# A token's two expert rows summed by TensorE, and four modulation chunks moved from the end of the first expert layer into the even output product

**Profile.** The page is one execution under the profiler, slowest core; times in us unless marked ns, Lnnn a source line. Parts: engine busy times, 40 slices in busy tenths (PEclk is TensorE's granted clock), DMA queues, the critical chain, the costliest instruction groups (busy, mean ns, idle before and its releaser), DMA issues.

```text
span 2448.3 us, 35722 instructions
## 1 busy us (share of the span) xinstructions
PE 2328.7 (95%) x13970; PEld 1693.3 (69%) x13970; DVE 1188.2 (49%) x2716; ACT 477.9 (20%) x1082; POOL 601.6 (25%) x390
## 2 busy tenths in 40 slices
PE   6999999899977898998899999999999999999999
PEld 3785744534323465333588888999998888899996
DVE  2467632411004444232446887645654688764553
ACT  2123231211112322211201122022210112202220
POOL 3111100100002001000130006537843000663793
PEclk9999999999997999999999999999999999999999
DMA  8513388689997418999744333445454443344543
GB/s 279 148 35 121 124 327 306 234 305 375 378 393 286 164 63 297 358 380 383 273 142 138 138 138 139 172 160 165 155 184 151 138 138 138 138 173 138 173 164 112
DMA packets 293559, 503.22 MB, mean 206 GB/s; under 512 B 22896, under 2 KB 115312, under 8 KB 293392
## 3 DMA queue, kind: packets, MB, share of 16 engines
q1 hardware_dynamic: 282880, 476.48, 55.4%
q0 software_dynamic: 3840, 13.24, 1.7%
q10 hardware_dynamic: 6672, 11.21, 1.2%
HBM read 490.81 MB, written 10.09 MB: 205 GB/s over the span
## 4 chain that ended last, share of the span: by engine, by line
PE 84%; DVE 4%; DMA 4%; SPq 4%; issue 1%; DVEq 1%; ACT 1%; ACTq 0%; POOLq 0%; POOL 0%
PE bank L3548 22%; PE bank L3572 16%; PE bank L3567 5%; PE bank L2213 4%; PE bank L1280 3%; PE bank L727 3%; PE bank L2784 2%; PE bank L2935 2%; SPq L585 2%; DMA ring<-in_ada_w 2%; PE bank L761 2%; PE bank L291 2%; PE bank L1311 2%; SPq L1159 1%; PE bank L2993 1%
## 5 line engine op out<-in xcount | busy, mean ns | idle before, releaser
L3548 PE MATMUL bank<-hT,ring 128*128 128x256 f32 x2048 | 452.9, 380 | 0.0
L3548 PEld LDWEIGHTS bank<-hT,ring 128*128 128x128 f32 x2048 | 384.5, 190 | 52.6 <-issue 2.7
L4062 DVE SCALAR_TENSOR_TENSOR y_conf<-y_glu,s_cw,y_conf 128x256 f32<-128x256 f32 x480 | 194.9, 478 | 0.8
L4432 POOL TENSOR_TENSOR y_sacc<-y_cx,s_sw 128x512 f32<-128x512 f32 x24 | 32.7, 1364 | 469.2 <-DVE y_conf L4062 466.1
L3572 PE MATMUL bank<-hT,ring 128*128 128x128 f32 x1056 | 125.4, 275 | 0.0
L3572 PEld LDWEIGHTS bank<-hT,ring 128*128 128x128 f32 x1056 | 121.8, 192 | 0.1
L943 DVE TENSOR_TENSOR hidA<-sgT,bank 128x256 f32<-128x256 f32 x16 | 6.7, 421 | 193.9 <-ACT sgT L888 87.1
L291 PE MATMUL bank<-ring,silu_c 128*32 128x512 f32 x384 | 55.5, 702 | 36.4 <-DMA ring<-in_ada_w 31.2
L3572 PE MATMUL bank<-hT,y_qkv 128*128 128x128 f32 x736 | 85.8, 275 | 0.0
L3572 PEld LDWEIGHTS bank<-hT,y_qkv 128*128 128x128 f32 x736 | 84.0, 192 | 0.0
L1627 POOL IOTA r_prio<- 128x16 f32 x2 | 0.3, 152 | 336.2 <-DVEq L139 336.2
(11 more groups left out here) (770 smaller groups left out, 4511.8 us busy)
## 6 DMA issues: line engine op xcount, KB each, us to landing
extra<-in_exp_w SPq DMA_DIRECT2D x72, 1024.0 KB, 12.9
ring<-in_exp_w SPq DMA_DIRECT2D x72, 1024.0 KB, 13.6
ring<-in_ada_w SPq DMA_DIRECT2D x24, 2048.0 KB, 10.6
ring<-in_w_in SPq DMA_DIRECT2D x24, 2048.0 KB, 7.6
ring<-in_w_up SPq DMA_DIRECT2D x44, 1024.0 KB, 6.9
ring<-in_w_in SPq DMA_DIRECT2D x32, 1024.0 KB, 7.6
spare<-in_exp_w SPq DMA_DIRECT2D x24, 1024.0 KB, 12.9
h_tok<-in_exp_w SPq DMA_DIRECT2D x18, 1024.0 KB, 13.0
```

Of the source, the lines that this page charges most:

```text
L3548: mm = pe.matmul(b, w[:, k, j * P:(j + 1) * P], moving(k), start=(k == 0), stop=(k == KT - 1))
L4062: ins = dve.scalar_tensor_tensor(conf[:, f, :], src, cw[:, f, k:k + 1], conf[:, f, :], ALU.mult, ALU.add)
```

**Old kernel.**

| | us |
|---|---|
| time, median of 3 | 2450.55 (2449.39 to 2451.02) |
| the profiled execution: its time | 2450.02 |
| its span | 2448.3 |
| even output product, 342 to 435 | 93.0, PE busy 88.5, granted clock 1.00, DMA 294 GB/s |
| experts of layer 0, the part that waits for weights, 640 to 739 | 99.0, PE busy 84.5, DMA 387 GB/s |
| from the last expert product to the odd mixer, 739 to 781 | 42.0, PE busy 23.7, DVE busy 29.1, granted clock 0.72, DMA 374 GB/s |

**Reference program.**

```python
mod_lat = (silu_c @ ada_w[l] + ada_b[l])[:, None, :]
sh1, sc1, g1, sh2, sc2, g2 = jnp.split(mod_lat, 6, axis=-1)   # chunks 0,1 | 2,3 | 4,5 | 6,7 | 8,9 | 10,11
...
h = modulate(x, norm_ffn_g[l], sh2, sc2)                       # rms_norm(x, g) * (1 + scale) + shift
for e in range(N_EXPERTS):
    y = y + comb[:, e:e + 1] * ((jax.nn.silu(h @ w1[e]) * (h @ w3[e])) @ w2[e])   # two weights per token are not zero
x = x + g2 * y
```

**Change tried.** VectorE writes the routing weights of each tile onto diagonals (128x128, two per tile) while it waits for the last experts. TensorE multiplies a diagonal with a tile of gathered rows, so that both rows of a token are weighed and summed in a PSUM bank. VectorE then needs one multiplication by the gate and one addition per tile. The four modulation chunks leave the expert layer, so that the ring goes to the odd mixer's weights at once, and go into `project_even`, which now makes all twelve. Each tile has two PSUM banks of its own.

```diff
@@ def moe
-            later = Modulation([(1, c) for c in LATER], [extra[1][:, b * COLS:(b + 1) * COLS] for b in range(4)],
-                               all_gates, [2, 3], [4, 5, 6, 7])
-            later.stream(0, len(LATER))
...
             def turn_banks(i):
-                return bank[2 * (i % 2)], bank[2 * (i % 2) + 1]
+                return bank[2 * i], bank[2 * i + 1]
+
+            diag = extra[1][:, 0:2 * nt * P].rearrange("p (c m s) -> p c m s", c=2, m=nt)
...
                     turn_hidden(p, N_EXP - 1)
                     down(p, N_EXP - 1)
-                pe.wait_ge(ye_ready, n * parts[N_EXP] + 2)
-                for f in range(len(LATER) + 1):
-                    if f < len(LATER):
-                        later.product(pe, f)
-                    if f:
-                        later.add_up(pe, f - 1, [0])
-                fill(pe, bank[0], 8)
+                    pe.wait_ge(ye_ready, p * parts[N_EXP] + (parts[N_EXP] + 2))
+                    for c in range(2):
+                        for i in range(nt):
+                            pe.wait_ge(yg_landed[i], p * 32 + (16 * c + 16))
+                            for a in range(2):
+                                mm = pe.matmul(turn_banks(i)[a][:, :], diag[:, c, i, :], yg(i, c)[:, a * COLS:(a + 1) * COLS],
+                                               start=(c == 0), stop=(c == 1))
+                            if c:
+                                mm.then_inc(yg_summed, 1)
+                pe.wait_ge(yg_added, n * nt + 3)
+                fill(pe, bank[0], 12)
...
-                def add_row(i, c):
-                    row = yg(i, c)
+                def weights_on_diagonals():
+                    for c in range(2):
+                        for i in range(nt):
+                            ins = dve.tensor_scalar(diag[:, c, i, :], ident[:, :], wgt_of[:, i, c:c + 1], None, ALU.mult)
+                    return ins
+
+                def add_sums(i):
+                    row = yg(i, 0)
                     m = tiles[i]
-                    dve.scalar_tensor_tensor(row, row, wgt_of[:, i, c:c + 1], gateb[:, 1, int(m < CT), :], ALU.mult, ALU.mult)
+                    for a in range(2):
+                        cols = slice(a * COLS, (a + 1) * COLS)
+                        dve.tensor_tensor(row[:, cols], turn_banks(i)[a][:, :], gateb[:, 1, int(m < CT), cols], ALU.mult)
                     dve.drain()
                     return dve.tensor_tensor(x[:, m, :], row, x[:, m, :], ALU.add)
...
+                    weights_on_diagonals()
                     multiply(p, N_EXP - 1)
                     for i in range(nt):
-                        dve.wait_ge(yg_landed[i], p * 32 + 16)
-                        add_row(i, 0)
-                    for i in range(nt):
-                        dve.wait_ge(yg_landed[i], p * 32 + 32)
-                        add_row(i, 1).then_inc(yg_added, 1)
+                        dve.wait_ge(yg_summed, p * nt + (i + 1))
+                        add_sums(i).then_inc(yg_added, 1)
                         dve.drain()
...
@@ def project_even
-            at = [1, 2, 3, 4, 5, 7, 9, 11]
-            second = Modulation([(1, c) for c in (0, 1, 2, 3, 4, 5, 10, 11)],
+            at = [1, 2, 3, 4, 5, 6, 7, 9, 10, 11, 12, 13]
+            second = Modulation([(1, c) for c in (0, 1, 2, 3, 6, 7, 8, 9, 4, 5, 10, 11)],
                                 [part[:, b, :] for b in range(4)], gates, [4, 5], [6, 7])
...
-            second.stream(3, 8)
+            second.stream(3, 12)
```

More of the change, by code:

```diff
@@ L60 @@
 FIXED = 3
-LATER = [6, 7, 8, 9]
 EXTRA = 3
@@ L509, in modulated, with moe @@
             st.end()
-    def moe(l, tiles, gateb, extra, extra_free, all_gates):
+    def moe(l, tiles, gateb, extra, extra_free):
         widths = WIDTHS[l]
@@ L626, in moe @@
             yg_landed = [sem(f"yg_landed{m}_") for m in range(nt)]
-            yg_added = sem("yg_added")
+            yg_summed, yg_added = sem("yg_summed"), sem("yg_added")
             ring_free = signal(f"ring_free{l}")
@@ L681, in moe @@
                 used_at[chunks[0] - RING + j] = (ring_free, 1)
-            later = Modulation([(1, c) for c in LATER], [extra[1][:, b * COLS:(b + 1) * COLS] for b in range(4)],
-                               all_gates, [2, 3], [4, 5, 6, 7])
-            later.stream(0, len(LATER))
-            f1, a1, b1, r1, k1 = bank_full.n, act_out.n, bank_free_act.n, rows_scaled.n, mix_kept.n
+            f1, a1, r1 = bank_full.n, act_out.n, rows_scaled.n
             def mods(m, k):
@@ L779, in _ @@
                 with pe.Fori(0, n) as p:
+                    pe.wait_ge(yg_added, p * nt + nt)
                     pe.wait_ge(picks_ready, p + 1)
@@ L907, in _ @@
                 load_root(act)
-                later.copy(act, 0)
                 for i in range(nt):
-                    later.copy(act, i + 1) if i < 3 else None
                     act.wait_ge(yg_added, n * nt + (i + 1))
@@ L920, in _ @@
                         scale, shift = mods(m, k)
-                        ins = act.activation(hT[:, k, i * P:(i + 1) * P], turn_banks(i)[0][:, k * P:(k + 1) * P],
-                                             ACT.Identity, scale=scale, bias=shift)
-                    ins.then_inc(bank_free_act.sem, 1)
+                        act.activation(hT[:, k, i * P:(i + 1) * P], turn_banks(i)[0][:, k * P:(k + 1) * P],
+                                       ACT.Identity, scale=scale, bias=shift)
             @st.vector
@@ L1053, in high_rows @@
                         scale, shift = mods(tiles[i], k)
-                        ins = dve.tensor_scalar(hT[:, k, i * P:(i + 1) * P], turn_banks(i)[1][:, (k - 4) * P:(k - 3) * P],
-                                                scale, shift, ALU.mult, ALU.add)
-                    ins.then_inc(mix_kept.sem, 1)
+                        dve.tensor_scalar(hT[:, k, i * P:(i + 1) * P], turn_banks(i)[1][:, (k - 4) * P:(k - 3) * P],
+                                          scale, shift, ALU.mult, ALU.add)
                 for i in range(nt):
                     scale_rows(i)
-                    if i == 1:
-                        for f in range(len(LATER)):
-                            later.keep(dve, f, [0])
                     if i:
@@ L1067, in moe, with moe_summed @@
             act_out.n += 2 * nt
-            bank_free_act.n += nt
             rows_scaled.n += nt
-            mix_kept.n += nt
             st.end()
-    def moe_summed(l, tiles, gateb, extra, extra_free, all_gates):
+    def moe_summed(l, tiles, gateb, extra, extra_free):
         widths = WIDTHS[l]
@@ L4473, in first_layer @@
             modulated(modc[l], 1, tiles)
-        (moe, moe_summed)[l](l, tiles, gates[l], extra, extra_free[0], gates)
+        (moe, moe_summed)[l](l, tiles, gates[l], extra, extra_free[0])
     def chunk_buffers(mem, l):
```

**Predicted.** TensorE was taken to limit the even output product, and VectorE to stand just behind the modulation weights' DMA at the expert layer's end. 10.9 us minus about 4.8 gave 6 us more: 2456.5 us, between 2450 and 2462.

**Effect.** New time over old: 1.0040, so close to no change.

| | before | after |
|---|---|---|
| time, median (lowest to highest), us | 2451.02 (2449.36 to 2451.55) | 2460.67 (2458.48 to 2464.62) |
| ratio, 95% interval | | 1.0040 (1.0031 to 1.0050) |

The changed kernel is slower by 0.40%, some 9.7 us. Timed once more on another chip it was slower by 0.33% (1.0021 to 1.0044). The profiled execution took 2464.62 us, the slowest of its seven, so the stages are compared by their lengths and not by its end.

The account below looks back on a forecast made before the run.

Parts of the forecast that it names:

- 10.9 us more in the even output product: Even output product, TensorE the limit: four more modulation chunks at about 2.7 us each make the stage 10.9 us longer.
- about 4.8 us less at the end of the expert layer: End of the expert layer: odd mixer starts at about 775 to 777, 4 to 5.5 us earlier against the shifted start.
- All of it passes through to the experts: Even output product to experts: expert weights should still be there when the experts begin, so all 10.9 us pass through.
- VectorE's last addition comes earlier: End of the expert layer: second rows land at about 752 to 753; last addition ends near 764.5, before the change 766.55.
- the forecast's case for a faster kernel: Expert layer's end: gathers 4 us sooner, tail 8 us, time about 2448 us; chance of faster by over 0.2%: 0.08.
- From the last addition to the odd mixer 10 to 12 us: After VectorE's last addition: norm, turns and modulation need some 10 to 12 us, the VectorE and TensorE chain being the same.

**Why the prediction was right in direction and short in size.**

It said: slower, 2456.5 us and at most 2462, as 10.9 us more in the even output product and about 4.8 us less at the end of the expert layer. The time was 2460.67 us against 2451.02, slower by 0.40%. The main cause is the one forecast: four modulation chunks went from a place where TensorE waited to one where it is the limit. With those four chunks made there a second time, and nothing else changed, the kernel took 0.38% more, almost the whole of it.

- **Four chunks at 2.7 us of TensorE's time each make the stage 10.9 us longer.** The mechanism held, the size was short. From the first half product to the router the kernel took 100.0 us for 87.7, so 12.2 us more. 11.4 of it lie in the products themselves, 2.8 us a chunk. The other 0.9 lie at the stage's end, where the granted clock was 0.64 in a stretch of 4 us, between the two levels of 1.2 and 2.4 GHz, and 1.00 before the change. TensorE had been busy without a gap until just before and had then waited twice, 0.7 and 1.1 us; the kernel before has the same two waits at full clock.
- **All of it passes through to the experts.** It did. With the four chunks made twice, the stretch from the router to the last expert product took 299.0 us for 298.5, so nothing of the later start was made up, although the experts wait for weights there.
- **No cost among the experts was forecast; 2.1 us came.** TensorE newly waits, ahead of the experts, on a semaphore that frees a bank. Its starting value was given by the weight queue only behind a load that itself waits for the routing. With that value given first, the stretch went back from 300.6 to 298.5 us. The line that adds the wait, `pe.wait_ge(yg_added, p * nt + nt)` ahead of the first product of the pass, stands in the whole diff and not among the lines shown of it. The routing also lost 1.6 us to the lower clock, 9.0 us for 64 products that took 7.4, but in the three kernels with twelve chunks and without the new wait no more than half a microsecond of that is left at the last expert product.
- **VectorE's last addition comes earlier, as the second rows land at 752 to 753, TensorE sums a tile in 1 to 2 us and four tiles follow at 2.6 us.** This step failed. VectorE began 23.8 us after the start of the last expert product, where the forecast had about 20, and its last addition ended after 34.7 us, later than before (32.8). The first tile's second rows, forecast 18 to 19 us after that product's start, landed after about 21.8, as late as before (21.6): their gather started 13.7 us after it in both kernels, behind the last expert's store, and took 8.1 us for 7.9. It had as much of the weights beside it as before, for the odd mixer's 6 MB took the ring's place at once. With those weights held back the gathers landed in 5.2 us, VectorE began after 21.6 us and the last addition ended after 32.4; so the forecast's case for a faster kernel, gathers 4 us sooner, held in part but was worth 2.3 us. The second rows then took TensorE 2.0 us, the upper end of the forecast, and the rest took VectorE 2.75 us a tile, a little more than forecast. As a tile's sum needs both rows, no work of VectorE is left to do while the second rows travel. Before, almost half of its eight passes ran in just that time.
- **So the sum by TensorE gains nothing.** With VectorE adding the rows as before, without the new wait and only the chunks moved, the kernel took 1.0033 (1.0022 to 1.0045) of the time before, against 1.0040 (1.0031 to 1.0050) with the sum. From the last expert product to the odd mixer it took 44.5 us without the sum and 45.1 with it, or 44.3 with it where the wait ahead of the experts was taken away. Eight passes that are hidden for about half their length end as early as four that all come last.
- **From the last addition to the odd mixer 10 to 12 us.** Right: 10.4 for 14.1. This is all that the freed end gave: 3.7 us less here, 1.9 more ahead of it, 1.7 us in sum where 4.8 were forecast. Behind it even that was lost again: the odd mixer's first 96 products took 44.5 us for 41.5 (42.9 in a second trace), at a granted clock of 0.66 in their first 9 us. For this the forecast had no term.

By the stages of the trace, 12.2 and 2.1 less 1.7 make 12.6 us up to the odd mixer; the medians say 9.7. With 12.6 us more the time would have been 2463.6 us, above the forecast's range: each of its three terms was off to the same side, and that the time lies inside is in part luck. A second trace of the changed kernel gives 12.4 us for these stages, so the gap lies outside them. Ahead of the first half product eight executions differed by 2.4 us, and behind the odd mixer's start, with the same program, they took between 1664.4 and 1670.8 us. All of the latter scatter arises in the first 494 us there; the lower clock in the odd mixer's first products is a part of it, and the rest was not traced.

**What to carry to other kernels.**

Moving work to another stage is worth what stands behind it in the old place and costs its full busy time in the new one, if that engine is the limit there; here taking 23 us of transfer out of the chain brought the next stage only 1.7 us nearer, because the next chain stood right behind. Halving the passes of an engine is no gain where the removed half ran in the shade of a transfer: ask when the first of the remaining passes can start, not how many are left. And a semaphore with a starting credit is as late as the queue that gives it.

**What the runs showed of the hardware.**

- GpSimd's issue of an indirect DMA took 0.97 us while VectorE was idle (changed kernel) and 1.86 to 1.95 us while VectorE weighed and added rows from SBUF (kernel before, same four gathers). The Trainium skill, "Trainium Architecture — The Big Picture" (What this means for kernel authors), says that VectorE and GpSimd share a port pair by an exclusive lock and not by splitting its bandwidth. The doubled issue agrees with a shared port; no run here shows the lock itself.
- A gather of one tile's rows landed in 5.2 us (median) with the weight queue empty and in 8.1 to 8.8 us with it full. The Trainium skill, "DMA: Bandwidth & Descriptors" (Queues, rings and completion order), says that each DMA engine takes turns between the queues that have work; the trace agrees in so far as the gather was slowed by 3 to 4 us and did not wait for the 6 MB ahead of it to end: in the changed kernel the first gather had landed by 760.9 us, the last of those weights 30.2 us after their issue at 743.3.
- The granted clock fell to 0.57 to 0.68 in a stretch of 4 us and to 0.72 in one of 6 us in all six traces with twelve chunks in the even output product, and in neither of the two with eight, although the waits of TensorE ahead of those places, 0.7 and 1.1 us and 0.7 and 1.3 us, are the same. It is not the DMA traffic alone: with 390 GB/s at that time and eight chunks the clock stayed at 1.00. What sets it stays open.
